# Latent attention: head sums of squares in groups of four, each on its own 32 output rows

## The edit

The key sums are issued as one group of four after tile 5, the query sums as two groups of four, one after tile 13 and one after tile 17. Inside a group, sum g reads its own square buffer (there are now four) and writes output rows 32g to 32g+31, of which two carry a head. ScalarE and VectorE therefore work on 128 rows of `hd_r`, `hd_rhi` and `hd_rlo` instead of 8, and the two clears of `hd_rhi` and `hd_rlo` on GpSimd go. GpSimd's pooling now waits for the evacuation of the pooling inputs instead of `lat_ready`. The second spread waits for nothing of its own any more, and the turn of the query sums transposes 128 rows instead of 8.

```diff
-            def square_sum(n):
-
-                pe.wait_ge(hd_sq, n + 1)
-                if n == 5:
-                    pe.wait_ge(kr_copied, 1)
-                lhs = sel[:, 16:24] if n == 0 else sel[:, 8 - 2 * n:16 - 2 * n] if n < 5 else sel[:, 45 - n:53 - n]
-                pe.matmul(ps[0:8, 4 if n < 5 else 5, :], lhs, hd_q[n % 2][:, :], start=(n in (0, 5)), stop=(n in (4, 12))).then_inc(hd_stat, 1)
-
-            square_sum(0)
+            pe.wait_ge(hd_sq, 1)
+            pe.matmul(ps[:, 4, :], sel[:, 0:P], hd_q[1][:, :], start=True, stop=False).then_inc(hd_stat, 1)
+
+            def key_sums():
+
+                pe.wait_ge(hd_sq, 5)
+                for g in range(4):
+                    mm = pe.matmul(ps[32 * g:32 * g + 32, 4, :], sel[:, P:P + 32], hd_q[KEY_SQUARE[g]][:, :], start=False, stop=True)
+                mm.then_inc(hd_stat, 1)
+
+            def query_sums(m):
+
+                pe.wait_ge(hd_sq, 9 + 4 * m)
+                if m == 0:
+                    pe.wait_ge(kr_copied, 1)
+                for g in range(4):
+                    mm = pe.matmul(ps[32 * g:32 * g + 32, 5, :], sel[:, P + 32 + 32 * m:P + 64 + 32 * m], hd_q[g][:, :], start=(m == 0), stop=(m == 1))
+                mm.then_inc(hd_stat, 1)
+
...
-                else:
-                    pe.wait_ge(la_norm, max(v - 1, 1))
-                own = free(ident_r[:, :], v, [[0, P]])
+                elif v > 1:
+                    pe.wait_ge(la_norm, v - 1)
+                own = free(ident_r[:, :], 32 * (v // 2) + v % 2, [[0, P]])
...
             for i in range(2, 6):
                 mla_out(i)
-                square_sum(i - 1)
+            key_sums()
             for i in range(6, 9):
                 mla_out(i)
             for i in range(1, 8):
                 mla_out(8 + i)
-                square_sum(4 + i)
+                if i == 5:
+                    query_sums(0)
                 for v in SPREAD_AT.get(i, []):
                     spread(v)
-            square_sum(12)
             for i in range(16, 20):
                 mla_out(i)
+                if i == 17:
+                    query_sums(1)
...
-                mm = pe.transpose(ps[:, 6, 8 * n:8 * n + 8], hd_r[0:8, n * P:(n + 1) * P], ident[0:8, 0:8])
+                mm = pe.transpose(ps[:, 6, n * P:(n + 1) * P], hd_r[:, n * P:(n + 1) * P], ident)
```

On ScalarE:

```diff
+            def head_square(i):
+
+                mla_done(act, 8 + i)
+                act.wait_ge(hd_stat, 2 + i // 4)
+                act.activation(hd_q[i % 4][:, :], ps[:, (t0 + 8 + i) % 4, :], ACT.Square).then_inc(hd_sq, 1)
```

More of the change, by code:

```diff
@@ L87 @@
 _at = 0
-for _name, _n in [("ident", P), ("ones", P), ("band", 384), ("perm1", P), ("causal", P), ("twice", P), ("sel", 48),
+for _name, _n in [("ident", P), ("ones", P), ("band", 384), ("perm1", P), ("causal", P), ("twice", P), ("sel", 224),
                   ("rope", S), ("count", 4 * S), ("levels", 7 * P)]:
@@ L242, in build @@
         t5 = place("t5", hid(31), [P, S])
-        pc2 = place("pc2", hid(33), [P, 2 * P + 48])
-        causal, twice, sel = pc2[:, 0:P], pc2[:, P:2 * P], pc2[:, 2 * P:2 * P + 48]
+        pc2 = place("pc2", hid(33), [P, 2 * P + 224])
+        causal, twice, sel = pc2[:, 0:P], pc2[:, P:2 * P], pc2[:, 2 * P:2 * P + 224]
         rope = place("rope", ROPE, [P, S])
@@ L250, in build @@
         k_h = place("k_h", XL_AT, [P, MLA_HEADS, S])
-        hd_q = [place(f"hd_q{e}", hid(34 + e), [P, S]) for e in range(2)]
+        hd_q = [place(f"hd_q{e}", hid(tile), [P, S]) for e, tile in enumerate((34, 35, 8, 9))]
         hd_r, rq = sq, rstd[:, 0:4 * MLA_HEADS]
@@ L361, in build @@
         SCORE_BANKS = [[3], [2, 0], [1]]
+        KEY_SQUARE = [0, 2, 3, 1]
         SPREAD_AT = {2: [0, 1], 3: [2, 3], 4: [4], 5: [5], 6: [6], 7: [7]}
@@ L739, in _ @@
             act.dma_start(rope[:, :], cc("rope", S)).then_inc(rope2_landed, 16)
-            act.dma_start(pc2[:, :], const_in[:, CCOL["causal"]:CCOL["causal"] + 2 * P + 48]).then_inc(rope2_landed, 16)
+            act.dma_start(pc2[:, :], const_in[:, CCOL["causal"]:CCOL["causal"] + 2 * P + 224]).then_inc(rope2_landed, 16)
             act.dma_start(cnt[:, :, :], cc("count", 4 * S).rearrange("p (a n) -> p a n", a=4)).then_inc(rope2_landed, 16)
@@ L760, in _ @@
             act.wait_ge(acc_evac, T0["a_in"] + 6)
-            square(0, lat[:, 5, :])
+            act.activation(hd_q[1][:, :], lat[:, 5, :], ACT.Square).then_inc(hd_sq, 1)
             for i in (1, 0):
@@ L773, in _ @@
                 src = ps[:, (t0 + i) % 4, :]
-                if i:
-                    act.wait_ge(hd_stat, i)
-                act.activation(hd_q[(1 + i) % 2][:, :], src, ACT.Square)
+                if i == 3:
+                    act.wait_ge(hd_stat, 1)
+                act.activation(hd_q[KEY_SQUARE[i]][:, :], src, ACT.Square)
                 act.activation(k_h[0:MLA_NOPE, 2 * i + 1, :], src[MLA_NOPE:2 * MLA_NOPE], ACT.Copy).then_inc(hd_sq, 1)
@@ L781, in _ @@
             act.activation(k_h[MLA_NOPE:P, :, :], free(ps[MLA_NOPE:P, 5, :], 0, [[0, MLA_HEADS], [1, S]]), ACT.Copy).then_inc(kr_copied, 1)
-            act.wait_ge(hd_stat, 5)
-            act.activation(hd_r[0:8, :], ps[0:8, 4, :], ACT.Sqrt, bias=par[0:8, COL["eps"]:COL["eps"] + 1], scale=1.0 / MLA_QK).then_inc(hd_std, 1)
+            act.wait_ge(hd_stat, 2)
+            act.activation(hd_r[:, :], ps[:, 4, :], ACT.Sqrt, bias=pc("eps", 0), scale=1.0 / MLA_QK).then_inc(hd_std, 1)
             split_hi((c0 + 7, 0))
-            mla_done(act, 8)
-            square(5, ps[:, (t0 + 8) % 4, :])
+            head_square(0)
             act.wait_ge(hd_rstd, 1)
-            act.wait_ge(u_pad, 3)
-            act.activation(hd_rhi[0:8, :], hd_r[0:8, :], ACT.Copy).then_inc(hd_rhi_ready, 1)
+            act.activation(hd_rhi[:, :], hd_r[:, :], ACT.Copy).then_inc(hd_rhi_ready, 1)
             for i in range(1, 8):
-                mla_done(act, 8 + i)
-                square(5 + i, ps[:, (t0 + 8 + i) % 4, :])
+                head_square(i)
                 if i == 6:
@@ L796, in _ @@
                         act.activation(pl_hi[:, g, :], u_p[:, g, PAD:PAD + S], ACT.Copy).then_inc(pl_hi_ready, 1)
-            act.wait_ge(hd_stat, 13)
+            act.wait_ge(hd_stat, 4)
             act.wait_ge(hd_rsplit, 1)
-            act.activation(hd_r[0:8, :], ps[0:8, 5, :], ACT.Sqrt, bias=par[0:8, COL["eps_qk"]:COL["eps_qk"] + 1]).then_inc(hd_std, 1)
+            act.activation(hd_r[:, :], ps[:, 5, :], ACT.Sqrt, bias=pc("eps_qk", 0)).then_inc(hd_std, 1)
             split_hi((c0 + 8, 0))
@@ L1440, in _ @@
             dve.wait_ge(hd_std, 1)
-            dve.reciprocal(hd_r[0:8, :], hd_r[0:8, :]).then_inc(hd_rstd, 1)
+            dve.reciprocal(hd_r[:, :], hd_r[:, :]).then_inc(hd_rstd, 1)
             mla_evac(7)
@@ L1446, in _ @@
             dve.wait_ge(hd_rhi_ready, 1)
-            dve.tensor_tensor(hd_rlo[0:8, :], hd_r[0:8, :], hd_rhi[0:8, :].bitcast(F32), ALU.subtract).then_inc(hd_rsplit, 1)
+            dve.tensor_tensor(hd_rlo[:, :], hd_r[:, :], hd_rhi[:, :].bitcast(F32), ALU.subtract).then_inc(hd_rsplit, 1)
             mla_evac(9)
@@ L1459, in _ @@
             dve.wait_ge(rq_turned, 1)
-            dve.reciprocal(rq, ps[:, 6, 0:4 * MLA_HEADS]).then_inc(hd_rstd, 1)
+            dve.reciprocal(rq.rearrange("p (n m g) -> p n m g", n=BLK, m=2), free(ps[:, 6, :], 0, [[P, BLK], [1, 2], [32, 4]])).then_inc(hd_rstd, 1)
             def cols(e):
@@ L1676, in _ @@
             pool.wait_ge(u_pad, 1)
-            pool.wait_ge(lat_ready, 5)
-            pool.memset(hd_rhi[:, :].bitcast(F32), 0.0).then_inc(u_pad, 1)
-            pool.memset(hd_rlo[:, :].bitcast(F32), 0.0).then_inc(u_pad, 1)
+            pool.wait_ge(acc_evac, T0["a_in"] + 10)
             def window(i, g, shift=0):
@@ L2490, in _constants @@
     put("twice", ((i >= MLA_NOPE) & (j >= MLA_NOPE) & (i % MLA_ROPE == j % MLA_ROPE)).astype(np.float32))
[L2491 to L2495, removed]
+    sel = np.zeros((P, 224))
+    for g in range(4):
+        sel[MLA_NOPE:MLA_QK, 32 * g:32 * g + 2] = 1.0
+    sel[:MLA_NOPE, P] = 1.0
+    sel[MLA_NOPE:, P + 1] = 1.0
+    sel[:MLA_QK, P + 32] = 1.0
+    sel[:MLA_QK, P + 65] = 1.0
     put("sel", sel)
```

## What the kernel has to compute

```python
q = (rms_norm_2(q_lat, q_a_norm) @ w_q_up).reshape(b, s, MLA_HEADS, QK_HEAD_DIM)
kv = (rms_norm_2(kv_lat, kv_a_norm) @ w_kv_up).reshape(b, s, MLA_HEADS, QK_NOPE_DIM + V_HEAD_DIM)
k_nope, v = jnp.split(kv, [QK_NOPE_DIM], axis=-1)
k_rope_h = jnp.broadcast_to(k_rope[:, :, None, :], (b, s, MLA_HEADS, QK_ROPE_DIM))
k = jnp.concatenate([k_nope, k_rope_h], axis=-1)
q = rms_norm_2(q, q_head_norm)
k = rms_norm_2(k, k_head_norm)
```

## Where the time went without the edit

| | |
|---|---|
| time, median of 3 | 2807.09 us (2806.55 to 2807.89) |
| the profiled execution: time, span | 2806.94 us, 2805.1 us |
| TensorE matmul busy, share of the span | 2777.2 us, 99% |
| VectorE, ScalarE, GpSimd busy | 1427.8, 1000.6, 521.2 us |
| share of PE in the chain that ended last | 97% |
| matmuls of the sums (line 2184) | 26 instructions, mean 594 ns, 13.3 us busy from 1370 to 1500 us |
| the twenty tiles, first matmul to last | 1401.42 to 1450.58 us |

### One profiled run, no edit

How to read it: one execution, slowest core, us unless ns; L and a number is a source line. 1 busy time by engine, 2 the same in 40 slices (tenths; PEclk the granted TensorE clock), 3 DMA queues, 4 the chain that set the end, 5 groups by cost and what they waited for, 6 DMA issues and landing times.

```text
span 2805.1 us, 33663 instructions
## 1 busy us (share of the span) xinstructions
PE 2777.2 (99%) x12834; PEld 2292.9 (82%) x12834; DVE 1427.8 (51%) x1387; ACT 1000.6 (36%) x1086; POOL 521.2 (19%) x370
## 2 busy tenths in 40 slices
PE   8999999999999999999999999999999999999999
PEld 6978789878888888888768888888888888888887
DVE  5778766556564444443576444434443455643422
ACT  3433534444442243432253443323433222243421
POOL 1134104040011220052132110121000221500100
PEclk9999999999999999999999999999999999999999
DMA  4222123322222322223301223222222323222232
GB/s 164 76 75 70 41 105 120 105 75 91 103 90 105 105 93 102 92 103 105 111 31 67 98 90 105 94 103 103 94 100 91 113 96 104 91 92 102 90 105 90
DMA packets 38812, 265.96 MB, mean 95 GB/s; under 512 B 4304, under 2 KB 4688, under 8 KB 7248
## 3 DMA queue, kind: packets, MB, share of 16 engines
q1 hardware_dynamic: 37152, 259.01, 26.6%
q10 hardware_dynamic: 1584, 5.86, 0.6%
HBM read 262.76 MB, written 2.10 MB: 94 GB/s over the span
## 4 chain that ended last, share of the span: by engine, by line
PE 97%; DVE 1%; ACT 1%; DMA 0%; issue 0%; POOL 0%; DVEq 0%; SPq 0%; POOLq 0%; ACTq 0%
PE ps L1738 30%; PE ps L1739 30%; PE ps L1740 30%; PE ps L1894 1%; PE ps L2286 1%; PE ps L2007 1%; PE ps L2260 1%; PE ps L1916 1%; PE ps L1976 0%; PE ps L2184 0%; DVE w_lo L876 0%; PE ps L2272 0%; PE ps L1990 0%; PE ps L1778 0%; DMA stage<-in_stream 0%; ACT w_hi L444 0%
## 5 line engine op out<-in xcount | busy, mean ns | idle before, releaser
L1738 PE MATMUL ps<-x_hi,w_hi 128*128 128x512 f32 x2400 | 944.5, 394 | 12.4 <-DVE w_lo L951 12.4
L444 ACT ACTIVATE w_hi<-stage 128x2048 fp32r<-128x2048 f32 x241 | 462.7, 1920 | 1355.8 <-PE ps L1740 1354.4
L1740 PE MATMUL ps<-x_hi,w_lo 128*128 128x512 f32 x2400 | 934.7, 389 | 0.0
L1739 PE MATMUL ps<-x_lo,w_hi 128*128 128x512 f32 x2400 | 934.6, 389 | 0.0
L876 DVE TENSOR_TENSOR w_lo<-stage,w_hi 128x2048 fp32r<-128x2048 f32 x241 | 604.3, 2507 | 402.3 <-ACT w_hi L444 402.3
L1738 PEld LDWEIGHTS ps<-x_hi,w_hi 128*128 128x128 f32 x2400 | 451.1, 188 | 109.0 <-DVE x_lo L958 12.4
L1739 PEld LDWEIGHTS ps<-x_lo,w_hi 128*128 128x128 f32 x2400 | 451.2, 188 | 95.3 <-issue 3.6
L1740 PEld LDWEIGHTS ps<-x_hi,w_lo 128*128 128x128 f32 x2400 | 450.9, 188 | 94.8
L1738 PE MATMUL ps<-f_hi,w_hi 128*128 128x512 f32 x880 | 342.7, 389 | 0.0
L1739 PE MATMUL ps<-f_lo,w_hi 128*128 128x512 f32 x880 | 342.3, 389 | 0.0
L1740 PE MATMUL ps<-f_hi,w_lo 128*128 128x512 f32 x880 | 342.3, 389 | 0.0
(11 more groups left out here) (393 smaller groups left out, 2628.0 us busy)
## 6 DMA issues: line engine op xcount, KB each, us to landing
stage<-in_stream SPq DMA_DIRECT2D x242, 1024.0 KB, 4.9
h<-in_x SPq DMA_DIRECT2D x4, 512.0 KB, 7.3
h<-in_x ACTq DMA_DIRECT2D x2, 1024.0 KB, 5.4
out_x<-h SPq DMA_DIRECT2D x8, 256.0 KB, 5.9
stage<-in_stream SPq DMA_DIRECT2D x4, 256.0 KB, 8.2
mem_raw<-in_mem ACTq DMA_DIRECT2D x1, 1024.0 KB, 4.9
cnt<-in_constants ACTq DMA_DIRECT2D x1, 1024.0 KB, 6.9
mask_f<-in_constants ACTq DMA_DIRECT2D x1, 448.0 KB, 4.5
```

What stands on the lines that cost most here:

```text
L444: act.activation(w_hi[slot][:, :], stage[slot][:, :], ACT.Copy).then_inc(hi_ready, 1)
L1738: pe.matmul(out_ap, wh, xh, start=first, stop=False)
L1739: pe.matmul(out_ap, wh, xl, start=False, stop=False)
L1740: return pe.matmul(out_ap, wl, xh, start=False, stop=last)
```

## Timing with the edit

The edit hardly moved the run time (-0.21%).

| | before | after |
|---|---|---|
| time, median of 19 runs each | 2807.27 us (2806.55 to 2808.33) | 2801.37 us (2800.3 to 2802.37) |
| the profiled execution: time, span | 2806.94, 2805.1 us | 2800.89, 2799.1 us |
| first matmul of tile 0 to start of the query-sum transposes | 1401.42 to 1450.51: 49.09 us | 1401.57 to 1444.46: 42.89 us |

The ratio of after to before is 0.9979, with a 95% interval of 0.9972 to 0.9986: 5.9 us faster. After the start of the transposes nothing more is lost or won: the first turn of the scores starts 6.62 us behind the transposes in both traces (1457.13 less 1450.51, and 1451.08 less 1444.46).

The account below looks back on a forecast made before the run. TensorE bounds the kernel: twelve sums at 13.9 us become three batches at 7.4 us, a gross gain of 6.5 us, which waits and wider transposes cut to about 2.5 us net; predicted 2804.4 us, range 2800.8 to 2807.6.

Parts of the forecast that it names:

- Sum by sum cost before: TensorE's queue before the change: each interrupting sum costs 1.16 us, twelve of them 13.9 us.
- Length of a batch: Four sums on TensorE: strips overlap, second passes wait for first; 2.2 us plus 0.3 us switches, 7.4 us for three.
- With all four strips truly parallel some 4.8 us: Alternative case for the batches on TensorE: all four strips run truly parallel, net gain some 4.8 us.
- VectorE's 4.99 us weight remainder sets tile 6: Tile 6's bank is emptied only after VectorE's remainder, at 1413.7 us, so it starts 0.5 us earlier, not 3.
- the first spread: Behind the key batch: the hd_rlo step holds the first spread for another 1.3 us.
- the pooling tiles: Near the end they wait for pl_lo, 2.49 us on VectorE behind late query evacuations; about 2 us of stall.
- the 0.84 us ahead of the second spread: TensorE's wait before the second spread: the change removes its 0.84 us.
- The wider transposes: Turn of the query sums: four full-width transposes cost 0.2 us more.
- Serial strips, the way to end slower: Strips don't overlap at all: a batch takes 4.1 us, and the added lateness gives about 2809 us.
- within 0.2%: Whole kernel: time after the change within 0.2% of before, chance 0.76.
- faster by over 0.2%: Whole kernel: time after the change lower by over 0.2%, chance 0.20.

## Afterwards

### Why the prediction was right in direction and too small in size

**Main cause.** The kernel became 5.9 us faster (2807.27 to 2801.37 us) because matmuls that write different strips of 32 output rows run side by side. Eight matmul records, four sums of squares of two f32 passes each, take 1.06 us when the sums go to four strips and 3.62 us when all four go to the same strip at the same places in the queue; with all batches on one strip the kernel took 2807.2 us, the time of before. All of it happens in the stage, the twenty tiles of the latent projections up to the transposes of the query sums: 6.2 us shorter, of which 1.2 us also need the earlier start of GpSimd's pooling, as the part on the weight remainder tells.

**Sum by sum cost before: right.** The forecast read 1.16 us for each sum off the distance of starts and 13.9 us for twelve.

**Length of a batch: the step that failed.** The forecast let strips overlap but made the second f32 pass of a strip wait for its own first pass at the head of an in-order queue: five pass lengths, 2.2 us, plus 0.3 us for switches, 7.4 us for three batches and a gross gain of 6.5 us. The trace shows two pass lengths: four matmuls start together at 1410.72 us, the other four 0.45 us behind, and a batch costs 1.20 us in the queue, switches included. Three batches cost 3.6 us, and the gross gain is 10.3 us. Whether the compiled program lays out the first passes of all strips ahead of the second ones, or the engine does it, was not tried. The Trainium skill (TensorE: Matmul & The Clock Gate, section "Measured speedup vs the span model") gives a measured speedup of 2.38 times for three column tiles of 32, which are what is called strips here. The trace agrees in kind: 3.62 to 1.06 us is 3.4 times for four strips, where the forecast's 2.2 us would have been 1.6 times.

**"With all four strips truly parallel some 4.8 us": right to within what it left out.** The forecast named this case and didn't choose it. It was the one that came true, and the measured gain of 5.9 us is 1.1 us beyond it. The missing piece is the next point.

**VectorE's 4.99 us weight remainder sets tile 6: right as a wait, wrong in size.** Tile 6, the first behind the key batch, needs a PSUM bank that VectorE empties only after it has computed the low part `w_lo` of a block of weights, the remainder. The forecast took its 4.99 us for fixed. It took 3.77 us, because the change also starts GpSimd's pooling earlier, and the remainder ends 2.14 to 2.15 us after GpSimd's first add in all six traces, while elsewhere such a remainder takes 2.29 us in all. With the late pooling put back into the changed kernel the remainder took 5.00 us, TensorE waited 2.19 us instead of 0.97 us ahead of tile 6, the stage grew by 1.2 us, and the kernel took 2803.47 us. With the early pooling alone in the kernel before, the time stayed at 2806.91 us. The Trainium skill (SBUF — State Buffer, section "SBUF: two separate sides") says that an operation of VectorE with two SBUF inputs and one of GpSimd that reads SBUF exclude each other on a shared pair of ports, and that the one which starts second waits for the whole instruction of the other; these ends agree with it.

**The other waits: right.** For the first spread (the matmul that copies a head's reciprocal root over 128 rows) 1.3 us were forecast and 1.45 us measured; for the pooling tiles about 2 us and 1.63 us; the 0.84 us ahead of the second spread went. The wider transposes, forecast to cost 0.2 us, held up the next matmul by 0.1 us and nothing behind it. The waits, 3.8 us more than before, are why 10.3 us of removed work shortened the stage by only 6.2 us. One of them was shown by taking it away: with the pooled split done in VectorE's and ScalarE's idle time after query tile 11, the stage was 1.85 us shorter again and the kernel took 2798.78 us.

**Serial strips, the way to end slower: ruled out for this change, and priced too high.** The forecast gave 2809 us with batches of 4.1 us, though its own terms, eight passes of 0.43 us and 0.3 us for the switches, make 3.7 us. The kernel whose batches share a strip took 2807.2 us, no slower than before, with batches of 3.62 us that cost 3.76 us in the queue.

**Range and chances.** The time lay inside the range by 0.6 us, at its lower edge, and owes that to the range's width: the forecast 2804.4 us meant a gain of 2.7 us, less than half of what came. The measured change is 0.21%, with an interval of 0.14 to 0.28%, so it lies on the border between "within 0.2%", given 0.76, and "faster by over 0.2%", given 0.20. The 0.76 rested on the long batch and the fixed remainder. The two errors had the same sign, 1.3 us in each of the two query batches and 1.2 us at tile 6; with the forecast's net gain of 2.5 us they make 6.3 us, against 6.2 us in the stage.

### What to carry to other kernels

Sums over partitions that need only a few output rows should be gathered and sent to different 32-row strips: four cost what one did (1.20 against 1.16 us), while gathering them on one strip gained nothing. Price such a change by what other engines have to finish in the meantime: of 10.3 us taken off TensorE, 3.8 us came back as waits for VectorE and ScalarE. Look then at which of those waits hangs on work that could stand earlier; moving one block of it shortened the stage by another 1.85 us.

### What the runs showed of the hardware that was not expected

- An f32 matmul of two passes does not keep the next strip waiting: four first passes start within 0.03 us and four second passes 0.45 us later, eight records in 1.06 us.
- VectorE's remainder of 2048 elements a partition ends 2.14 to 2.15 us after GpSimd's four-block add, whether it took 3.77 or 5.00 us itself. GpSimd pays too: its add took 3.60 us when it started at 1407.34 us, and 5.12 us when it started at 1404.75 us, while VectorE was in the middle of three two-input subtractions (`lat_lo`, 1404.52 to 1406.41 us). That these are what held it up is read from the times; no run moved them.
